# A decoder trunk on one core: the second mixer's residual and the last norm in another order

## The edit

Behind the attention (norm 2), DVE moves tile 0's statistics (`deviation`) between the gating and the adding of tile 1's first half, and does its share of moving tile 0's transposed rows out of PSUM (`modulated(3, 0, 1, 14)`) after the gating of tile 1's second half and ahead of its residual and statistics; PE gets six `keep_clock` matmuls behind the first transposes, and waits for DVE's chunks only ahead of the second half of the shared expert's first product. ACT's program in this stretch is not touched: tile 0's norm, the root of tile 1's variance, then its chunks of tile 0.

In the last norm ACT normalises tile 0 as it does in the other norms; the gain and the bias of tile 0 are applied by Pool for columns 0 to 767 and by DVE for the other 256. Tile 1 is finished by DVE as before. The store of tile 0 waits for both.

```diff
+POOL_COLS = 768
...
@@ sync
             sp.wait_ge(x_done, 1)
+            sp.wait_ge(x_done_pool, 1)
             sp.dma_start(out[0, 0:P, :], x[:, 0, :]).then_inc(out_done, 16)
...
@@ gpsimd
             gain(pool, G, step, 2)
+            pool.wait_ge(last_norm_in, 32)
+            pool.wait_ge(norm_ready, TT * 3 + 1)
+            step(G.tensor_tensor(x[:, 0, 0:POOL_COLS], x[:, 0, 0:POOL_COLS], lnp[:, 0, 0:POOL_COLS], ALU.mult))
+            step.settle()
+            G.tensor_tensor(x[:, 0, 0:POOL_COLS], x[:, 0, 0:POOL_COLS], lnp[:, 1, 0:POOL_COLS], ALU.add).then_inc(x_done_pool, 1)
...
@@ scalar
             load_sqrt()
-            for t in range(TT):
-                deviation_root(3, t)
+            norm(3, (0,))
+            deviation_root(3, 1)
...
@@ vector: residual is cut in two
             def residual(n, t, b, nw=None):
+                gated(n, t, b, nw)
+                added(n, t, b)
+
+            def gated(n, t, b, nw=None):
                 y = PS[:, mixer_bank(n, t) + b, :]
...
                 V.tensor_tensor(y, y, gate[:, n % 2, c], ALU.mult).then_inc(y_read, 1)
+
+            def added(n, t, b):
+                y = PS[:, mixer_bank(n, t) + b, :]
+                c = slice(b * HALF, (b + 1) * HALF)
                 dve.wait_ge(y_read, 2 * TT * n + 2 * t + b + 1)
...
             def finish(t, c):
-                dve.wait_ge(centred, t + 1)
+                dve.wait_ge(centred, 1)
...
@@ vector: last_norm
                 residual(3, 1, 0, nw)
-                inverse(0)
-                dve.wait_ge(last_norm_in, 32)
-                step.settle()
-                centre(0)
+                deviation(3, 0)
                 residual(3, 1, 1, nw)
                 variance(3, 1)
-                finish(0, slice(0, D))
+                dve.wait_ge(last_norm_in, 32)
+                dve.wait_ge(norm_ready, TT * 3 + 1)
+                step(V.tensor_tensor(x[:, 0, POOL_COLS:], x[:, 0, POOL_COLS:], lnp[:, 0, POOL_COLS:], ALU.mult))
+                step.settle()
+                V.tensor_tensor(x[:, 0, POOL_COLS:], x[:, 0, POOL_COLS:], lnp[:, 1, POOL_COLS:], ALU.add).then_inc(x_done, 1)
                 centre(1)
...
@@ vector: norm
-                else:
+                elif n == 1:
                     residual(n, 1, 0, nw)
                     deviation(n, 0)
-                residual(n, 1, 1, nw)
+                else:
+                    gated(n, 1, 0)
+                    deviation(n, 0)
+                    added(n, 1, 0)
+                    gated(n, 1, 1)
+                    dve.wait_ge(sum_read, 24)
+                    modulated(3, 0, 1, 14)
+                    added(n, 1, 1)
+                if n < 2:
+                    residual(n, 1, 1, nw)
                 variance(n, 1)
...
@@ vector: moe
-                modulated(m, 0, 1, 4 * m + 2)
+                if L == 0:
+                    modulated(m, 0, 1, 4 * m + 2)
...
@@ tensor: moe, layer 1
                     transpose_h(m, 0)
+                    keep_clock(6, 0)
                     pe.wait_ge(hT_act, 16)
-                    pe.wait_ge(hT_dve, 12)
                     shared_up(0, range(KD // 2))
                     transpose_h(m, 1)
+                    pe.wait_ge(hT_dve, 12)
                     shared_up(0, range(KD // 2, KD))
```

More of the change, by code:

```diff
@@ L367, in build @@
         var_ready, dev_ready, stat_ready, norm_ready = sem("var_ready"), sem("dev_ready"), sem("stat_ready"), sem("norm_ready")
-        centred, x_done = sem("centred"), sem("x_done")
+        centred, x_done, x_done_pool = sem("centred"), sem("x_done"), sem("x_done_pool")
         x_ready = [sem(f"x_ready{t}") for t in range(TT)]
```

## What the kernel has to compute

```python
for i in range(DEPTH):                                   # 2 layers
    mod = (cs @ ada_w[i] + ada_b[i])[:, None, :]
    sh1, sc1, g1, sh2, sc2, g2 = jnp.split(mod, 6, axis=-1)
    hm = x * (1.0 + sc1) + sh1
    y = multiscale_pool_mixer(hm, ...) if i % 2 == 0 else dilated_attention_mixer(hm, ...)
    x = layer_norm(ALPHA * x + (1.0 + g1) * y, ln1_g[i], ln1_b[i])
    hf = x * (1.0 + sc2) + sh2
    y = moe_ffn(hf, ...)
    x = layer_norm(ALPHA * x + (1.0 + g2) * y, ln2_g[i], ln2_b[i])
```

## Where the time went without the edit

| | |
|---|---|
| time, median of 3 runs | 1459.62 us (1458.75 to 1459.72) |
| profiled execution: time, span | 1457.42 us, 1455.4 us |
| PE busy | 1405.8 us (97% of the span) |
| DVE, ACT, POOL busy | 611.5, 400.9, 46.1 us |
| chain that ended last, by engine | PE 90%, DVE 5%, DMA 3%, issue 1%, ACT 1% |
| DMA | 522.39 MB, mean 359 GB/s |

### One profiled run, no edit

How to read it: one execution, slowest core, us unless ns; L and a number is a source line. 1 busy time by engine, 2 the same in 40 slices (tenths; PEclk the granted TensorE clock), 3 DMA queues, 4 the chain that set the end, 5 groups by cost and what they waited for, 6 DMA issues and landing times.

```text
span 1455.4 us, 18024 instructions
## 1 busy us (share of the span) xinstructions
PE 1405.8 (97%) x6980; PEld 770.7 (53%) x6982; DVE 611.5 (42%) x1173; ACT 400.9 (28%) x630; POOL 46.1 (3%) x38
## 2 busy tenths in 40 slices
PE   8999999999999999999999999799999999999994
PEld 4645444444444444487888887454444444444442
DVE  1776222222222312378878678652222222222215
ACT  1323211212121211253555445421211212121211
POOL 0000200000000000021000000002000000000000
PEclk9999999999999999999999999999999999999998
DMA  9997999999999999978347450669999999999991
GB/s 387 429 413 292 401 425 427 428 427 430 427 430 426 429 426 428 423 286 310 137 190 263 184 209 40 254 261 415 429 426 429 428 427 429 427 430 427 428 425 56
DMA packets 42599, 522.39 MB, mean 359 GB/s; under 512 B 4752, under 2 KB 4880, under 8 KB 7472
## 3 DMA queue, kind: packets, MB, share of 16 engines
q1 hardware_dynamic: 40880, 515.79, 85.0%
q0 software_dynamic: 1664, 5.83, 1.2%
HBM read 520.55 MB, written 1.05 MB: 358 GB/s over the span
## 4 chain that ended last, share of the span: by engine, by line
PE 90%; DVE 5%; DMA 3%; issue 1%; ACT 1%; SPq 0%; DVEq 0%
PE psum L1689 30%; PE psum L1739 16%; PE psum L1675 9%; PE psum L1666 8%; PE psum L1814 6%; PE psum L1815 3%; PE psum L1817 3%; DMA weights<-in_pool_w_out 2%; PE psum L1606 2%; PE psum L1577 2%; PE psum L1818 1%; PE psum L1725 1%; PE psum L1861 1%; PE psum L1540 1%; PE psum L1884 1%
## 5 line engine op out<-in xcount | busy, mean ns | idle before, releaser
L1689 PE MATMUL psum<-weights,slots_of_tokens 128*64 128x512 f32 x2048 | 450.9, 592 | 0.3 <-issue 0.2
L1689 PEld LDWEIGHTS psum<-weights,slots_of_tokens 128*64 128x64 f32 x2048 | 154.4, 137 | 284.9 <-issue 284.9
L1739 PE MATMUL psum<-weights,hidden_T 128*64 128x512 f32 x1024 | 233.8, 598 | 7.6 <-DVE slots_T L1298 7.6
L1307 DVE SCALAR_TENSOR_TENSOR slot_rows<-psum,slot_weight,slot_rows 128x512 fp32r<-128x512 f32 x128 | 96.1, 751 | 203.9 <-ACT slot_rows L878 203.9
L1292 DVE TENSOR_TENSOR hidden<-gate,psum 128x256 f32<-128x256 f32 x64 | 26.9, 420 | 346.7 <-ACT gate L869 346.7
L1739 PEld LDWEIGHTS psum<-weights,hidden_T 128*64 128x64 f32 x1024 | 71.4, 136 | 134.7 <-issue 134.7
L1666 PE MATMUL psum<-slot_matrix,h_parts 128*128 128x512 f32 x512 | 141.6, 403 | 0.0
L1675 PE MATMUL psum<-slot_rows,slots_T 128*128 128x512 f32 x512 | 135.3, 406 | 3.1 <-DVE slot_rows L1307 3.1
L1814 PE MATMUL psum<-h_transposed_parts,slice_parts 128*128 128x512 f32 x384 | 137.1, 401 | 0.0
L869 ACT ACTIVATE gate<-psum 128x256 f32<-128x256 f32 x64 | 24.6, 385 | 397.8 <-PE psum L1689 397.8
L1675 PEld LDWEIGHTS psum<-slot_rows,slots_T 128*128 128x128 f32 x512 | 91.1, 188 | 72.0 <-issue 50.3
(11 more groups left out here) (205 smaller groups left out, 1285.0 us busy)
## 6 DMA issues: line engine op xcount, KB each, us to landing
weights<-in_exp_w_gu SPq DMA_DIRECT2D x128, 2048.0 KB, 12.3
weights<-in_exp_w_down SPq DMA_DIRECT2D x62, 2048.0 KB, 10.5
weights<-in_attn_w_in SPq DMA_DIRECT2D x27, 1024.0 KB, 7.7
slots_of_tokens<-in_ada_w SPq DMA_DIRECT2D x11, 2048.0 KB, 9.2
weights<-in_ada_w SPq DMA_DIRECT2D x8, 2048.0 KB, 14.5
slice_raw<-in_attn_w_in SPq DMA_DIRECT2D x9, 1024.0 KB, 5.6
weights<-in_ada_w SPq DMA_DIRECT2D x8, 1024.0 KB, 17.3
weights<-in_pool_w_in SPq DMA_DIRECT2D x4, 1024.0 KB, 20.9
```

The costliest lines, as they stand in the source:

```text
L1307: V.scalar_tensor_tensor(yw[:, 1, c], PS[:, BD + half, :], wslot[:, 0:1], yw[:, 0, c].bitcast(F32), ALU.mult, ALU.subtract).then_inc(lo.yl, 1)
L1689: last = mm(PS[j * SLOTS:(j + 1) * SLOTS, BGU, :], XgT[ob][:, k, s0:s0 + SLOTS], gu_w(ws + j, k), start=k == 0, stop=k == KD - 1, tile_pos ...
L1739: last = mm(PS[j * SLOTS:(j + 1) * SLOTS, BD + half, :], HT[:, k, j * SLOTS:(j + 1) * SLOTS], dn_w(ws + j)[:, k, half * HALF:(half + 1) * ...
```

## On the chip

About level: a run takes 0.25% more time than it did.

The changed kernel takes 1462.47 us (median of 12 runs, 1459.41 to 1466.12), the kernel before 1459.39 us in the same comparison (1456.97 to 1462.91). The medians lie 3.1 us apart; the measured ratio, 1.0025 with a 95% interval of 1.0015 to 1.0034, makes it about 3.6 us (0.0025 x 1459.4), and anything from 2.2 to 5.0 us. The change made the kernel slower. Forecast were 1459.9 us, between 1457.4 and 1462.4, and "within 0.2%" as the likeliest case.

What follows compares the result with a forecast made beforehand. The prediction took TensorE to bound most of the kernel (90% of the chain of waits), with VectorE setting the pace in two short stretches; +1.1 - 0.8 gave +0.3 us, so 1459.9 us, 8 times in 10 between 1457.4 and 1462.4.

Steps and rivals of the forecast that it cites:

- within 0.2%: Whole kernel: the time stays within 0.2% of the kernel before; chance 0.76.
- the late root: Behind the attention: ScalarE's root of tile 1's variance, at 933.41 before, comes near 935.2.
- ScalarE's order is untouched: Behind the attention: ScalarE still takes tile 1's root before its tile 0 chunks; the shared expert's first product begins 1.5 us later.
- I take +1.1 us: Behind the attention: net loss taken for the later first product, between clock outcomes of -0.3 us and about 3 us.
- held up by the six extra matmuls: Shared expert's first product: the clock stays up, it takes about 3.5 us and the delay is gone, -0.3 us.
- low throughout the product: Shared expert's first product: the clock is low throughout, and the loss is about 3 us.
- VectorE ... gains two of 256 columns (about 0.4 us each): Last norm: VectorE loses two 1.28 us passes, gains two short ones; tile 1 done 1.6 us sooner, 0.8 left after stores.
- The strongest way to the other side: First product and last norm: clock stays low through that product and Pool is slower beside VectorE, giving 1462.8 us.
- slower by over 0.2%: Whole kernel: the changed kernel is slower than before by over 0.2%; chance 0.14.
- both stretches pass to the end one for one: Behind the attention and in the last norm: time changes reach the end in full; TensorE runs without a gap into the experts.

## Looking back

### Why the prediction was wrong

The change costs about 3.6 us (ratio 1.0025), and the main cause is the order of ScalarE's work behind the attention. VectorE moves its four chunks of tile 0 ahead of tile 1's last residual, so tile 1's variance comes later; ScalarE, whose program was not changed, takes the root of that variance ahead of its own four chunks of tile 0, and TensorE needs these first. TensorE's clock falls in the wait, and the matmuls behind it run at half speed. With the root put behind the chunks and nothing else altered, the kernel took 1456.43 us (ratio 0.9986 to before), and the way from the first gating of norm 2 (VectorE's first product with the gate) to that of the last norm was 5.3 us shorter than in the changed kernel, 1.9 us shorter than before. The forecast saw the late root. It went wrong in two terms of its sum: the clock behind the late root (+1.1 us forecast, +3.4 measured) and the last norm (-0.8 forecast, +0.6 measured).

- **"ScalarE's order is untouched", so the first product begins 1.5 us later: right.** In the changed kernel ScalarE sat idle for 4.91 us at the root while, for the last 3.3 us of that, tile 0's rows waited in PSUM, and the shared expert's first product began 13.33 us after the first gating against 11.45 before, 1.88 later. With 22 instead of six of the extra matmuls whose result nobody reads, it began 12.90 us after the first gating, 1.45 later. The 0.43 us between the two go with a low clock ahead of the changed code, which held up the extra matmuls ahead of the transposes: the clock had fallen there in the profile of the changed kernel and not in that with 22.

- **"I take +1.1 us": the step that failed, a mis-sized term.** The forecast named two outcomes for the clock, held up by the six extra matmuls (-0.3 us; by its own figures, 1.5 us late less 1.7 us saved, -0.2) or low throughout the product (about +3), and took +1.1 between them without giving the working. The second came: the six extra matmuls lasted 1.47 us, TensorE then stood idle for 3.6 us, the clock fell to 1.2 GHz (0.50) shortly before the product, and all of it ran low, 6.55 us from its start to the next transposes against 5.03 before. Together with the late start of 1.88 us that is +3.4 us, measured at tile 1's transposes and found again, to 0.1 us, at the last norm 498 us later. The change behind the attention alone took 1462.41 us, ratio 1.0025, so this term is the whole result within the interval. That the clock was a price by itself is shown by 22 extra matmuls instead of six: the clock held, the product's matmuls took 3.70 us instead of 6.71, and the kernel 1458.09 us, ratio 0.9999, with ScalarE's chunks still behind the root. So both outcomes were priced about right, and the mistake was to put the term between them, nearer to the better one. The trace of before had held the hint: there too TensorE had been idle for 2.0 us ahead of the product and the clock had fallen; the change added 1.6 us to that idle time.

- **"VectorE ... gains two of 256 columns (about 0.4 us each)", so 0.8 us are gained at the end: wrong in sign.** The two passes took 1.08 and 1.91 us, 2.99 instead of 0.8, since they waited while Pool multiplied and added its 768 columns of the same tile; both ended 0.28 us after Pool's pass. Without Pool, VectorE took 1.23 us for a pass over all 1024 columns. With the change in the last norm alone the end came 17.73 us after the last norm's first gating instead of 17.16: +0.57 us where -0.8 was forecast (time 1458.91 us, ratio 1.0002, 0.9992 to 1.0012). With all of tile 0 on VectorE the end came after 17.16 us, no sooner than before, so the gain was not there without Pool either. The Trainium skill has the wait in "SBUF — State Buffer", section "Who interferes with whom": a VectorE instruction with two inputs in SBUF contends with a Pool instruction that reads SBUF, and whoever comes second blocks until the first is through. The trace agrees: Pool's first pass began at 1451.17, VectorE's at 1452.17, and VectorE's ended 0.28 us after Pool's, while the statistics beside it, with one operand in SBUF, took their usual 0.69 us (1451.12 to 1451.81). The forecast had considered a Pool slowed beside VectorE, and not that Pool would stop VectorE; Pool itself took 1.80 and 1.86 us, as forecast.

- **The strongest way to the other side** was named as a clock that stays low through the product and a Pool slower beside VectorE, 1462.8 us. The first half of it happened, and the result, 1462.47 us, lies 0.3 us below. The second half did not: Pool was not slowed, VectorE was, so the nearness of the number is in part luck. A time slower by over 0.2% was given a chance of 0.14, which looks too little: by the forecast's own times the wait ahead of the product would be about 3.5 us (an estimate: the transposes end 1.4 us sooner, at 932.0, six extra matmuls last 1.4 us, the product begins at 936.9), longer than the 2.0 us after which the clock had fallen before.

- **That both stretches pass to the end one for one: right.** The 3.40 us at tile 1's transposes were 3.38 us at the last norm, and with the change in the last norm alone tile 0's store left 0.56 us later and the end came 0.57 us later.

### What to carry to other kernels

When work is moved ahead on one engine, follow what it delays into the programs of the other engines: here ScalarE, which runs its program in order, waited 4.91 us for a delayed value although the next piece of its work, the one that was needed first, was ready for the last 3.3 us of it. A gap on TensorE can cost more than its length: here the clock fell in a gap of 3.6 us, and the matmuls behind it took 3.0 us longer than at the full clock. Extra matmuls that ended 3.6 us ahead of the real work did not hold the clock; those that reached up to 0.1 us ahead of it did. Work given to Pool is not free for VectorE where VectorE reads two operands from SBUF at the same time: in this kernel each such instruction lasted until 0.28 us after Pool's.

### What was not expected of the hardware

The granted clock fell in the attention's last head, ahead of all changed code, in three of the seven profiled kernels: the changed one (0.50 from about 920.6 to 927.4 us), the one with norm 2 alone (0.50 from about 922.2 to 925.6) and the one with the root moved (0.50 from about 919.1 to 925.9). It stayed at 1.00 in the other four. From ScalarE's last copy of `probabilities_T` to the first gating of norm 2 it took 4.40 us in those four, and 5.67, 4.74 and 5.71 us in the three: so the fall cost up to 1.3 us there. In the changed kernel the first gating came at 925.07 instead of 923.94, so 1.1 of the 5.1 us by which the two spans differ arose ahead of the changed code. All three kernels with the fall have the reordered norm 2, but so has the one with 22 extra matmuls, where the clock stayed up; each is one profile. Over 29 executions of the kernel before the mean granted clock ranged from 0.987 to 0.992, and by and large the longer ones had the lower clock (0.987 at 1460.98 us, 0.992 at 1456.85 us), so its clock too is low for longer in some executions than in others; where in them is not recorded. So part of the measured 3.6 us may come from how often the clock falls there, and whether the fall has to do with the change is left open.
